# Reordering the entry of a sparse-attention layer and its norms, with half of each page fetch issued by GpSimd

### What is the reference?

```python
def run(x, p, sample):
    for i in range(DEPTH):
        h = rms_norm(x, norm_g[i, 0])
        if i % N_MIXERS == 0:
            m, st_new = conv_module(h, ...)
        else:                                   # nsa_prompt or nsa_sample
            m, r_c, r_s, r_w = nsa_...(h, ...)
        x = x + rms_norm(m, norm_g[i, 1])
        f = squared_relu_mlp(rms_norm(x, norm_g[i, 2]), w_ff1[i], w_ff2[i])
        x = x + rms_norm(f, norm_g[i, 3])
        gate = jax.nn.sigmoid(x @ w_ple_gate[i] + b_ple_gate[i])
        x = x + gate * (p[i] @ w_ple[i])

def nsa_sample(h, cache_cmp_l, cache_sel_l, cache_win_l, page_table, ...):
    q, q_rot, kc, vc, ks, vs, kw, vw, gates = nsa_project(h, pos, w_in)
    past_cmp = cache_cmp_l[page_table]          # 8 pages of 128 rows for each sequence
    kcc, vcc = compress(full_cmp...)            # blocks of 32 rows, stride 16
    ...
    pc = softmax(q @ kcc)                       # compressed branch; its sums rank the blocks
    _, idx = top_k(score(pc), 16)               # 16 of 17 blocks of 64 rows are kept
    ps = softmax(q_rot @ ksb[idx])              # selected branch, over the pages
    pw = softmax(q_rot @ kw)                    # window branch, the last 512 rows
    return gates[0] * (pc @ vcc) + gates[1] * (ps @ vsb[idx]) + gates[2] * (pw @ vw)
```

### Which lines change?

Eight sets of edits make one change:

- The copy into `kv_pairs` and the store of `kv_cmp` are issued once the `kv_cmp` projection has been moved out of PSUM, not after the last value projection; `kv_pairs` and `w1` change place in SBUF. The reload of the sample's compressed keys follows directly behind `w1`; the store of `v_tok` moves behind the pages of sequence 2.
- The sample's compressed scores come before the products with `w1`, in another PSUM bank, and their softmax and the choice of the dropped block next. `qbd` has a place of its own, and GpSimd clears it earlier.
- The prompt's four softmax groups are subtracted and exponentiated before the sample loop; their division, transposition and copy move into the loop's first four turns.
- Of the eight pages of each sequence, SyncE issues the first four and GpSimd the last four, on semaphores of their own; both engines read the page numbers before they wait for the buffer.
- Pages of sequences 1 and 2 wait for the end of the `w1` products.
- The first norm's squares are summed by products for each chunk, without VectorE; ScalarE splits the first weight block before it takes the root.
- In the entry of each MLP the square sums of the norm run inside the loop over chunks.
- In the norms ahead of the MLPs VectorE updates and splits chunk m before it goes on, and the factors lie in a free product slot of PSUM.

```diff
-        BLOCKS += [("w1", 0), ("sel_pages", 0), ("sel_pages", 1)]
-        BLOCKS += [("win_k", 0), ("win_k", 1), ("win_v", 0), ("sel_pages", 2), ("win_v", 1)]
+        BLOCKS += [("w1", 0), ("sel_pages", 0), ("win_k", 0), ("win_v", 0), ("win_k", 1), ("sel_pages", 1), ("win_v", 1),
+                   ("sel_pages", 2)]
         for _b in range(2, NB):
             BLOCKS += [("win_k", _b)] + [("sel_pages", _b + 1)] * (_b + 1 < NB) + [("win_v", _b)]
...
-        PLACE.append((0, 9))
+        PLACE.append((BLK, 9))
...
+    _at[_sem] += 16 * (4 if _src == "sel_pages" else PAGES if _src.endswith("pages") else 1)
...
-DIRECT = (3, 7)
+DIRECT, MLP_NORM = (0, 3, 7), (3, 7)
...
+T_GROUPS = []
+for _b in range(NB):
+    T_GROUPS += [("probs", _b, _k) for _k in range(4)] + [("rows", _b - 1, 0)] * (_b > 0) + [("prompt", _b, 0)] * (_b < PT)
+T_GROUPS.append(("rows", NB - 1, 0))
+T_AT = {g: i for i, g in enumerate(T_GROUPS)}
+PHID_BANK = (6, 0)
+CMP_BANK = (6, 4, 5, 7)
...
-        kv_pairs = at_byte("kv_pairs", [P, 2, KV, SEQ], hb_byte)
+        w1 = at_byte("w1", [P, 2, 16, P], ring_byte + 4 * BLK)
+        kv_pairs = at_byte("kv_pairs", [P, 2, KV, SEQ], ring_byte)
         pc_t = at_byte("pc_t", [P, 4, SEQ], hb_byte)
...
-        pc = [sq_flat[:, 768:1280], sq_flat[:, 1280:1792], q_flat[:, 0:512], q_flat[:, 512:1024]]
+        pc_raw = at_byte("pc_raw", [P, PT, SEQ], hb_byte + 16 * SEQ)
+        pc = [pc_raw[:, n, :] for n in range(PT)]
         pc_s = sq_sum[:, 0:NB * NCS]
-        pc_t_s = q_flat[:, 4096:4608].rearrange("p (j t) -> p j t", j=4)
+        pc_t_s = at_byte("pc_t_s", [P, 4, P], hb_byte + 32 * SEQ)
         p_s = q_flat[:, 0:3328].rearrange("p (u n) -> p u n", u=2)
         p_p = q_flat[:, 0:4096].rearrange("p (u e n) -> p u e n", u=4, e=2)
...
+        def factors(n):
+
+            return slot(FIRST["up00" if n == 2 else "up10"] + 2) if n in (2, 6) else STAT
...
+                if (src, row) == ("w1", 0):
+                    sp.wait_ge(w_ready, W_OF["out"])
+                    sp.wait_ge(act_freed, FREED[FIRST["kv_cmp"] + 3][1])
+                    for e in range(2):
+                        for later in range(2):
+                            sp.dma_start(kv_pairs[64 * later:64 * later + 64, :, e:e + 3:2, 0:SEQ - later].rearrange(
+                                             "p v g t -> p (v g) t"),
+                                         kv_cmp[64 * e:64 * e + 64, :, later:SEQ]).then_inc(pairs_in, 16)
+                    sp.dma_start(out["kv_cmp"], kv_cmp[:, :, :]).then_inc(kv_cmp_stored, 16)
+                if src.endswith("pages"):
+                    sp.wait_ge(pages_in, 16)
+                    numbers = [sp.value_load(pages[0:1, row * PAGES + j:row * PAGES + j + 1], min_val=0, max_val=POOL - 1)
+                               for j in range(4 if src == "sel_pages" else PAGES)]
...
+                if src == "sel_pages" and row == 1:
+                    sp.wait_ge(phid_mm, 2)
...
-                    sp.wait_ge(pages_in, 16)
-                    for j in range(PAGES):
-                        page = sp.value_load(pages[0:1, row * PAGES + j:row * PAGES + j + 1], min_val=0, max_val=POOL - 1)
+                    for j, page in enumerate(numbers[0:4] if src == "sel_pages" else numbers):
                         sp.dma_start(to[:, j * 512:(j + 1) * 512],
                                      ext[src][bass.ds(page, 1), :, :].rearrange("o p n -> (o p) n")).then_inc(block_in[k], 16)
...
                 if (src, row) == ("w1", 0):
-                    sp.wait_ge(tile_done, FIRST["v_tok"] + 2 * TT)
-                    sp.wait_ge(act_freed, FREED[FIRST["v_tok"] + 2 * TT - 1][1])
-                    for e in range(2):
-                        for later in range(2):
-                            sp.dma_start(kv_pairs[64 * later:64 * later + 64, :, e:e + 3:2, 0:SEQ - later].rearrange(
-                                             "p v g t -> p (v g) t"),
-                                         kv_cmp[64 * e:64 * e + 64, :, later:SEQ]).then_inc(pairs_in, 16)
-                    sp.dma_start(out["kv_cmp"], kv_cmp[:, :, :]).then_inc(kv_cmp_stored, 16)
-                    sp.dma_start(out["v_tok"], v_tok[:, 0:PT, :]).then_inc(stored, 16)
-                    sp.dma_start(out["v_tok_s"], v_tok[0:NS, PT, :]).then_inc(stored, 16)
-                if (src, row) == ("win_v", 0):
                     sp.wait_ge(rot_done, 12)
                     sp.wait_ge(cmp_stored, 16 * 2)
                     sp.dma_start(k_cmp_s, k_kept.rearrange("p b (g c) -> p b g c", g=2)).then_inc(cmp_in, 16)
                     sp.dma_start(v_cmp_s, v_kept).then_inc(cmp_in, 16)
-                    sp.dma_start(out["k_rot"], k_rot[:, :, :]).then_inc(stored, 16)
+                    sp.dma_start(out["k_rot"], k_rot[:, :, :]).then_inc(kept_out, 16)
+                if (src, row) == ("sel_pages", 2):
+                    sp.wait_ge(act_freed, FREED[FIRST["v_tok"] + 2 * TT - 1][1])
+                    sp.dma_start(out["v_tok"], v_tok[:, 0:PT, :]).then_inc(kept_out, 16)
+                    sp.dma_start(out["v_tok_s"], v_tok[0:NS, PT, :]).then_inc(kept_out, 16)
...
             split_weights(C + 1, W_OF["out"])
+            pool.wait_ge(tile_done, FIRST["gates"] + 1)
+            nc.gpsimd.memset(qbd[:, :, :, :, :], 0.0).then_inc(qbd_zero, 1)
...
+            def other_pages(b):
+                lo, _ = PLACE[B_OF["sel_pages", b]]
+                numbers = [pool.value_load(pages[0:1, b * PAGES + j:b * PAGES + j + 1], min_val=0, max_val=POOL - 1)
+                           for j in range(4, PAGES)]
+                if b == 0:
+                    pool.wait_ge(tile_done, W_END[W_OF["out"] - 1])
+                elif b < 3:
+                    pool.wait_ge(phid_mm, 2)
+                else:
+                    pool.wait_ge(o_mm, b - 2)
+                for j, page in zip(range(4, PAGES), numbers):
+                    pool.dma_start(ring[:, lo + j * 512:lo + (j + 1) * 512],
+                                   ext["sel_pages"][bass.ds(page, 1), :, :].rearrange("o p n -> (o p) n")).then_inc(late_pages[b % 3], 16)
+
+            other_pages(0)
             pool.wait_ge(act_freed, FREED[FIRST["gates_t"]][1])
             pool.dma_start(gate_rows, gates[0:NS, PT, :]).then_inc(gate_moved, 16)
             pool.wait_ge(gate_moved, 16)
...
...
-            pool.wait_ge(kv_cmp_stored, 16)
-            pool.wait_ge(phid_mm, 2)
-            nc.gpsimd.memset(qbd, 0.0).then_inc(qbd_zero, 1)
+            for b in range(1, NB):
+                other_pages(b)
...
+                    if norm is not None:
+                        if k == 0:
+                            pe.wait_ge(std_ready, norm)
+                        pe.wait_ge(sq_ready, C * norm + k + 1)
+                        last = square_sums(mix[:, k, :], k == 0, k == C - 1)
                 if norm is not None:
-                    stats(norm)
...
+            def square_sums(src, first, end):
+
+                for i in range(4):
+                    last = nc.tensor.matmul(STAT_Q[32 * i:32 * i + 32, :], tab("mean")[:, 0:32],
+                                            src[:, QT * i:QT * (i + 1)], start=first, stop=end)
+                return last
...
+            pe.wait_ge(cmp_in, 16 * 2)
+            pe.wait_ge(qbd_ready, 1)
+            for b in range(NB):
+                for g in range(2):
+                    last = nc.tensor.matmul(ps[64 * g:64 * g + 64, 7, 64 * b:64 * b + 64],
+                                            qbd[:, b, g, :, :].rearrange("p e m -> p (e m)"), k_cmp_s[:, b, g, :],
+                                            start=True, stop=True)
+            last.then_inc(sc_mm, 1)
...
+                if v == 1:
+                    slot_free(FIRST["out"] + 0)
+                    slot_free(FIRST["out"] + 1)
+                    slot_free(FIRST["out"] + 2)
                 for j in range(16):
-                    last = nc.tensor.matmul(ps[:, 6, 128 * v:128 * v + 124].rearrange("p (g c) -> p g c", g=KV),
+                    last = nc.tensor.matmul(ps[:, PHID_BANK[v], 0:124].rearrange("p (g c) -> p g c", g=KV),
                                             w1[:, v, j, :], kv_pairs[:, v, :, 2 * j:2 * j + 16 * (NCP - 2) + 1:16],
                                             start=j == 0, stop=j == 15)
                 last.then_inc(phid_mm, 1)
+            pe.wait_ge(pc_ready, 1)
+            pe.wait_ge(tables_in, 16)
+            nc.tensor.matmul(ps[:, 5, :], tab("same_q"), pc_s, start=True, stop=True).then_inc(imp_mm, 1)
+            for j in range(4):
+                last = nc.tensor.transpose(ps[:, 4, 128 * j:128 * j + 128], pc_s[:, 128 * j:128 * j + 128], tab("ident"))
+            last.then_inc(ct_mm, 1)
...
+            pe.wait_ge(pw2_out, 1)
             for n in range(PT):
+                if CMP_BANK[n] == 4:
+                    pe.wait_ge(ct_out, 1)
+                elif CMP_BANK[n] == 5:
+                    pe.wait_ge(imp_read, 1)
```

(149 more changed lines are left out.)

51 lines of the change are left out of this document (30 added, 21 removed).

### What does the profiler show before the change?

How to read it: one execution, slowest core, us unless ns; L and a number is a source line. 1 busy time by engine, 2 the same in 40 slices (tenths; PEclk the granted TensorE clock), 3 DMA queues, 4 the chain that set the end, 5 groups by cost and what they waited for, 6 DMA issues and landing times.

```text
span 1894.2 us, 31064 instructions
## 1 busy us (share of the span) xinstructions
PE 1723.8 (91%) x13247; PEld 1590.9 (84%) x13247; DVE 762.7 (40%) x1160; ACT 616.7 (33%) x970; POOL 600.7 (32%) x286
## 2 busy tenths in 40 slices
PE   5998989799999999989983666999979999999998
PEld 4997879799999999889983433565979999999978
DVE  5999932520212122460520734777252021212242
ACT  4210145432313132333220333676333231312232
POOL 3551222142333333123312000455413323333311
PEclk9998999899999999989996787999989999999999
DMA  7249611133322222112228184000212222122211
GB/s 238 90 117 140 190 60 75 67 134 134 108 98 85 90 70 87 67 67 80 89 65 263 60 250 135 2 2 2 102 45 78 80 89 90 68 89 90 86 48 73
DMA packets 61276, 180.08 MB, mean 95 GB/s; under 512 B 22851, under 2 KB 23763, under 8 KB 47251
## 3 DMA queue, kind: packets, MB, share of 16 engines
q1 hardware_dynamic: 60466, 177.18, 29.0%
q10 hardware_dynamic: 128, 0.88, 0.3%
q0 software_dynamic: 544, 0.03, 0.0%
HBM read 167.02 MB, written 16.45 MB: 97 GB/s over the span
## 4 chain that ended last, share of the span: by engine, by line
PE 81%; DVE 6%; SPq 4%; DMA 3%; ACT 2%; issue 2%; POOL 1%; ACTq 0%; DVEq 0%
PE ps L651 21%; PE ps L653 21%; PE ps L652 21%; PE ps L752 5%; PE ps L995 2%; PE ps L692 2%; PE ps L1023 2%; PE ps L1006 2%; POOL w_lo L573 1%; SPq L512 1%; SPq L484 1%; SPq L485 1%; DMA attn_t<-in_win 1%; PE ps L914 1%; PE ps L850 1%
## 5 line engine op out<-in xcount | busy, mean ns | idle before, releaser
L573 POOL TENSOR_TENSOR w_lo<-w_raw,w_hi 128x2048 fp32r<-128x2048 f32 x98 | 452.8, 4621 | 891.5 <-ACT w_hi L1063 891.5
L651 PE MATMUL ps<-ha,w_hi 128*128 128x288 f32 x1920 | 574.6, 299 | 32.4 <-DVE hb L1420 15.1
L652 PE MATMUL ps<-hb,w_hi 128*128 128x288 f32 x1920 | 572.0, 298 | 0.0
L653 PE MATMUL ps<-ha,w_lo 128*128 128x288 f32 x1920 | 571.9, 298 | 0.0
L651 PEld LDWEIGHTS ps<-ha,w_hi 128*128 128x128 f32 x1920 | 366.7, 191 | 36.9 <-issue 22.7
L652 PEld LDWEIGHTS ps<-hb,w_hi 128*128 128x128 f32 x1920 | 366.9, 191 | 0.0
L653 PEld LDWEIGHTS ps<-ha,w_lo 128*128 128x128 f32 x1920 | 366.6, 191 | 0.0
L651 PE MATMUL ps<-hid_hi,w_hi 128*128 128x288 f32 x1024 | 301.8, 295 | 0.0
L653 PE MATMUL ps<-hid_hi,w_lo 128*128 128x288 f32 x1024 | 301.6, 295 | 0.0
L652 PE MATMUL ps<-hid_lo,w_hi 128*128 128x288 f32 x1024 | 301.6, 295 | 0.0
L1063 ACT ACTIVATE w_hi<-w_raw 128x2048 fp32r<-128x2048 f32 x98 | 186.9, 1907 | 171.1 <-PE ps L653 165.1
(11 more groups left out here) (247 smaller groups left out, 1999.5 us busy)
## 6 DMA issues: line engine op xcount, KB each, us to landing
w_raw<-in_w SPq DMA_DIRECT2D x98, 1024.0 KB, 4.8
ring<-in_sel_pages SPq DMA_DIRECT2D x64, 256.0 KB, 3.4
ring<-in_cmp_pages SPq DMA_DIRECT2D x40, 256.0 KB, 3.4
attn_t<-in_win SPq DMA_DIRECT2D x16, 512.0 KB, 6.5
cmp_hb<-in_cmp_pages SPq DMA_DIRECT2D x16, 256.0 KB, 2.9
x<-in_x SPq DMA_DIRECT2D x4, 576.0 KB, 5.8
out_y<-x SPq DMA_DIRECT2D x8, 288.0 KB, 2.1
big<-in_cmp_pages SPq DMA_DIRECT2D x8, 256.0 KB, 3.0
```

The costliest lines, as they stand in the source:

```text
L573: nc.gpsimd.tensor_tensor(w_lo[j % 2][:, :], w_raw[:, k, :], w_hi[j % 2][:, :].bitcast(F32), ALU.subtract).then_inc(w_ready, 1)
L651: nc.tensor.matmul(to, wh, chunk(hi, k, a * HT, HT), start=k == 0, stop=False)
L652: nc.tensor.matmul(to, wh, chunk(lo, k, a * HT, HT), start=False, stop=False)
L653: return nc.tensor.matmul(to, wl, chunk(hi, k, a * HT, HT), start=False, stop=k == C - 1)
```

### What were the times without the change?

| | |
|---|---|
| median of 3 runs | 1895.42 us (1894.66 to 1896.15) |
| profiled execution, time | 1896.06 us |
| profiled execution, span | 1894.2 us |
| busy share of the span | PE 91%, PEld 84%, DVE 40%, ACT 33%, POOL 32% |
| chain that ended last | PE 81%, DVE 6%, SPq 4%, DMA 3%, ACT 2%, issue 2% |
| mean granted TensorE clock | 0.954 of full speed |

### Did it help?

New time over old: 0.9677, so faster.

| | before | after |
|---|---|---|
| median | 1895.04 us (1885.04 to 1896.15, 4 runs) | 1833.28 us (1829.13 to 1835.32, 4 runs) |
| ratio | | 0.9677, 95% interval 0.9652 to 0.9702 |
| span of the profiled execution | 1894.2 us | 1833.6 us |
| chain that ended last, PE, DVE, DMA | 81%, 6%, 3% | 84%, 3%, 3% |
| mean granted TensorE clock | 0.954 | 0.962 |

What follows compares the result with a forecast made beforehand. Where the change acts, TensorE was taken to wait for transfers and for VectorE. Savings of 41 + 10 + 11 + 4 = 66 us gave a forecast of 1829 us, range 1804 to 1855.

Steps and rivals of the forecast that it cites:

- The term of 41 us: Between last value projection and first sample scores: transfer waits of 34 us and 7 us behind the prompt's softmax disappear.
- The term of 10 us in the loop: Sample loop: pages moved to GpSimd and numbers read ahead save 4.4 us in each of three refills, about 13, counted 10.
- The other way in which the forecast might have failed: Sample loop: GpSimd needs over 3 us more per page, six refills lose 72 us, time about 1901 us; slower 0.03.
- The term of 11 us at the start: Kernel start: first weight block, split behind the norm's chunks until 39.32, is split first so products follow chunks; 11 us saved.
- The term of 4 us for square sums in gaps between chunks: Two MLP entries: the square sums, 2.1 us each, run in gaps between chunks; 4 us saved.

### Why was the prediction right, and where single steps missed?

The forecast was 1829 us in a range of 1804 to 1855, from four savings of 41, 10, 11 and 4 us, 66 in sum; measured were 1833.3 us, 61.8 less than before, a ratio of 0.9677 (0.9652 to 0.9702). The main cause was named rightly: TensorE stood still at the attention's entry for transfers that could be started earlier. Of the four sizes the first was too small (41 against 50.8), the second was near (10 against 12.8) for another reason, and the last two were far too large (11 against 3.1, 4 against 0.7). That the errors nearly cancelled is luck.

**The main cause.** From the last value product to the first sample scores the kernel took 82.1 us before and 31.3 after: 50.8 of the 60.6 us by which the profiled span fell. With the copy of the key pairs, and all that is queued behind it, waiting for the value projection again, this stretch took 54.4 us and the kernel 1857.25; TensorE's wait for the reload of the sample's compressed keys rose from 5.0 to 28.1 us. With the reload and the store behind it put back behind the first pages, the wait was 14.3 us and the stretch 40.6. So the early start is worth 23.1 us of the stretch and the place in the queue 9.3, if they add up 32 of the 50.8. In the kernel before, SyncE spent 23.7 us, from 1003 to 1027, on issuing 16 pages that were needed only after 1070, ahead of the reload (L537, L538) for which TensorE stood still for 19.5 us, until 1039.96:

```profile
1003.20 23.69 SPq L485 DMA_DIRECT2D ring<-in_sel_pages  x16
1026.93 1.46 SPq L493 DMA_DIRECT2D attn_t<-in_win  x3
1028.50 0.70 SPq L537 DMA_DIRECT2D big<-k_kept  x1
1029.24 1.85 SPq L538 DMA_DIRECT2D big<-v_kept  x1
```

One thing did hold the copy back before: the pairs were written to the bytes of `hb`, which the value projection still read. The change moves them to the place of the weight buffers, and only so can the copy start under the projection. In the run with the late copy the pairs stayed in the new place; it gives the worth of the start, not of the place.

**The term of 41 us (transfer waits of 34, and 7 behind VectorE) was too small; 50.8 were measured.** The transfer waits fell by 28.9 us, since 5.0 of the reload's remained. The work between the compressed sample scores and the sample scores fell far more than the 7 us read from one line of the waits: before, 30.9 us lay there, with VectorE busy for 24.8 of them and TensorE at 0.61 of its clock; after, the sample's softmax runs under the products with `w1`, and 9.8 us lie between the end of these and the sample scores. A wait for one releaser prices one link of a serial chain and not the chain. With the four divisions of the prompt's softmax put back ahead of the loop, and all else as changed, the kernel took 1848.06 us, 0.0057 of the ratio or 11 us more; the first sample scores came as early as in the changed kernel, and the loop took 102.7 us and not 90.1. The share of taking the sample's scores first was not measured by itself.

**The term of 10 us in the loop (halved issue time) had the right size and the wrong reason.** The forecast took the gain from moving half of the page issues to GpSimd and from page numbers read ahead, together. The loop over the samples, from the first sample scores to the first prompt scores, fell by 12.8 us, from 102.9 to 90.1. With SyncE issuing all eight pages, their numbers read ahead, the ratio was 0.9664: giving half of the pages to GpSimd on top was worth nothing. With the numbers read in turn, behind the wait for the buffer, and SyncE still issuing all, the loop took 98.3 us against 87.3 and the kernel 11 us more by the ratio. Eight issues with their reads took 8.06 us, without them 4.15. So the reads taken off the path are enough for the gain of this part; what the halving would give without them was not tried. The other way in which the forecast might have failed, GpSimd needing over 3 us more for each page, did not occur: four of its issues took 2.29 us, and its pages landed in a median of 6.1 us against 5.3 for SyncE's.

The Trainium skill says of this, in "DMA: Bandwidth & Descriptors", section "Issuing engines are not separate DMA queues", that transfers started by several engines end on the same 16 transfer engines, and that starting them from several engines saves only the time of issuing. The runs agree: 0.9664 with one issuing engine, 0.9677 with two.

**The term of 11 us at the start rested on a misread row; 3.1 were measured at the first product.** The forecast expected 11 us from splitting the first weight block ahead of the norm. The row of a block's low part at 34.72 us was taken for the first block; it is the second. ScalarE had split the first at 16.82, and TensorE's first product began at 24.15, following VectorE's chunks already. After the change ScalarE split it at 13.70, and the first product began at 21.03. Both leads are 3.1 us: GpSimd made the low part right behind ScalarE (until 23.39 before, 20.27 after), and VectorE's split of the first chunk ended 0.6 us behind that in both. The norm's reciprocal, with the addition of squares off VectorE, came only 1.0 us earlier (17.03 and 16.01), and the second block's split 2.9 (34.72 and 31.81). No run took the two edits apart.

The lead of 4.6 us ahead of the first MLP is no measure of this edit. On the way there TensorE waits for cached pages of the compressed branch: 5.6 us before, 2.5 after, and 5.6 to 13.0 in the five runs whose code is the changed kernel's up to there. In all seven traces with the new start the first product came between 20.86 and 21.05, but the reciprocal of the norm ahead of the first MLP between 334.8 and 339.9, against 339.4 before.

**The term of 4 us for square sums in gaps between chunks was 0.7, and the entries became longer.** The forecast let the norm's square sums, 2.1 us in each MLP entry, vanish in gaps of TensorE between the chunks. Each entry took longer instead, 24.8 to 26.6 us in the first and 24.9 to 26.8 in the second. The squares are not to blame: with them put behind the loop over chunks again, the entries took 27.2 and 26.9 us, 0.6 and 0.1 more. What is left is VectorE's new order: it updates x, and the split of the same chunk then waits for ScalarE's part of it (0.78 us) with only one other operation to fill in, so that a chunk takes 2.33 us and not 2.12. With waits of 0.46 and 0.84 us for ScalarE at the first and the last chunk, the last split ends 23.2 us and not 20.0 after the reciprocal. This is read from the traces; no run put the old order back. The forecast left this order out of the sum.

### What carries over to other kernels?

Where an engine waits for a transfer, look up when it was issued and what stands ahead of it in the issuing queue: here a reload needed at once stood behind 24 us of issues needed 40 us later. Look up, too, whose bytes the transfer overwrites: the copy waited for a stage that it did not read, because that stage still read the place it was to be written to. Read the indices of a gather before the wait for its buffer; a second issuing engine comes after that, and only if issue time still shows. Before a row of the chain is priced, find out which of several like instructions it is, and do not pull the steps of an in-order engine together across another engine's answer.

### What did the runs show of the hardware?

The granted clock took a little back in a place where no instruction had changed. Ahead of the first MLP's third weight block TensorE had waited 2.8 us in both kernels; the products that follow came every 0.13 us before, and the first 12 of them every 0.24 us after, which is the 1.2 GHz level where the other is 2.4. These are the stretches from 380.80 (before) and 378.00 (after):

```profile
380.80:386.80 6.00, 5.97 (x45) 5.97 (x46) 2.01 (x3) 3.18 (x3) 1.37 (x1) 1.00 0.52 175
```

```profile
378.00:384.00 6.00, 5.98 (x35) 5.98 (x36) 2.01 (x3) 3.17 (x3) 1.38 (x1) 0.74 0.48 178
```

The mean granted clock is 1.00 of 2.4 GHz there before and 0.74 after, and 10 products fewer pass in 6 us, which is 1.3 us: the lead falls from 2.8 to 1.5 us between this point and the value projection. What TensorE did ahead of it differs in the entry, which was 1.8 us longer and had the square sums between its chunks. The place of the squares did not bring the clock down: with them put behind the chunks again it stayed at the lower level in all of the 6 us (0.50, 25 products). The five other runs, with the squares between the chunks, show 0.73 to 0.76. All seven have VectorE's new order and the longer entry; that this is the cause is not shown.

VectorE's operations with both inputs in SBUF did not end while GpSimd was at such an operation. Among VectorE's operations on two tensors of 128x576, the trace before and the trace after have 23 each that lasted over 0.9 us, up to 5.2, while GpSimd had one with two tensors in SBUF in work; every one ended 0.60 to 0.62 us after GpSimd's. The 41 before and 42 after that had one input in PSUM took under 0.83 us beside GpSimd. It fits that the first product at the start kept its distance to GpSimd's split, and that the first update of x in the MLP entries lasts 1.5 us after, while later ones take 0.75.

With pages from two queues the transfers of the loop come in bursts. This is the rate from 1030 to 1100 us after, in 40 equal slices:

```profile
GB/s 9 15 305 366 349 401 351 310 351 350 352 389 74 0 9 33 324 282 318 350 405 385 334 399 372 361 52 0 9 280 253 363 379 399 370 68 0 0 0 0
```

Within a burst, its edges aside, they run at 250 to 405 GB/s. Then they stand still until TensorE has used up the pages of the next buffer; GpSimd's issues waited 13.3 and 12.6 us for that. With all pages on SyncE's queue, at 8 issues in 4.15 us, the loop was no longer.
